# A hybrid encoder step on one Trainium2 core: VectorE's place for the routing chain in the mixing phase

## The chip, the cores and the metric

The program runs on one NeuronCore of a Trainium2 chip. Its engines run beside each other and each takes its instructions strictly in order: TensorE (PE; its weight loads are PEld), VectorE (DVE), ScalarE (ACT), GpSimd (POOL), and SyncE (SP), which here only issues DMAs. The metric is the device time of one execution in microseconds (us). The kernel before took 3588.89 us (median of 3 runs, 3588.49 to 3590.18).

## The reference, cut to what matters

One layer of a streaming encoder on 4096 prompt frames (one stream) and 8 running streams of 16 frames. RMSNorm and one input projection feed two head groups: a gated linear recurrence (RG-LRU) and a gated-delta group of 4 heads, worked in chunks. Their outputs are joined and projected, the residual is added, and a router with 4 groups of 8 experts follows. The parts that matter here:

```python
    lmat = jnp.where(strict, jnp.einsum('bhid,bhjd->bhij', kb, k) * decay, 0.0)
    t_inv = lax.linalg.triangular_solve(eye + lmat, ...)      # inverse of a lower triangle
    u = t_inv @ (v * beta[..., None])
    w = t_inv @ (kb * jnp.exp(gc)[..., None])
    v_new = u - w @ S
    attn = jnp.einsum('bhid,bhjd->bhij', q, k) * decay
    o = (q * jnp.exp(gc)[..., None]) @ S + attn @ v_new
...
    o = rmsnorm(o, gdn_ng) * silu(z)                          # "the normalised output"
    mixed = jnp.concatenate([out_a, o], axis=-1)
    x = x + mixed @ w_out
...
    g_logit = (xf @ rg_w + rg_b)                              # 4 groups
    grp = jnp.argmax(g_logit, axis=-1)
    p_grp = softmax(g_logit)[grp]
    e_logit = (xf @ re_w + re_b).reshape(-1, 4, 8)[grp]       # the 8 experts of that group
    top_v, top_i = lax.top_k(e_logit, 2)
    wts = jax.nn.softmax(top_v, axis=-1) * p_grp
```

## The kernel before, in words

The kernel has three phases one after the other: the input projection (about 0 to 1290 us of the span), the mixing (about 1290 to 2510 us) and the experts. Only the mixing phase, the function mix_phase, is touched.

The mixing works on 33 tiles of 128 frames: 32 of the prompt and one (the last) with the 8 running streams. It is software-pipelined. The table MIX is a list of steps such as `R.r1.dve`: a stage letter, the name of the step, the engine. One iteration walks once through the list, and each engine issues those steps of it that carry its name, in the list's order. What a step needs from another engine it awaits by semaphore, and an engine that waits in one step issues nothing behind it. So a row of the list never means "together"; only the order of the steps of one engine counts, and the semaphores.

In iteration i (from -9 to 33) the stages work on different tiles:

- E, F and H on tiles i+9, i+8 and i+7: squares and small factors of the keys and queries, the triangle G (step `F.G`) and the masked scores (`H.QK` on TensorE, `H.AT` on VectorE, `H.ATm` on GpSimd). E ends with `E.fsc` on VectorE: eight tiny instructions (L1522 to L1533) that make the factors of the tile and store them in st_all. They are read as sc two stages on.
- X on tile i+1: the inverse of the triangle is built up in levels of 16, 32 and 64 rows. A level is `X.W..` on TensorE, `X.I..` on VectorE (the sum with the identity, into WI; at level 64 only a copy), `X.T..` (or, at the last level, `X.Z64`) on TensorE from WI, and copies of the results on ScalarE (`X.T..c`, `X.Z..c`).
- Y on tile i: state, output, the normalised output (`Y.on` on VectorE, transposed by `Y.oT` on TensorE and multiplied in `Y.mx`, halved into fp16 parts by `Y.mh` on ScalarE and `Y.ml` on VectorE), and the output projection (`Y.outA0` to `Y.outA3`, `Y.outB0` to `Y.outB7`, on TensorE).
- R on tile i-1: residual, second norm, and the router. `R.lg` on TensorE makes the scores, `R.r0` on VectorE takes them out of PSUM. `R.r1` on VectorE (L1674 to L1694) is the routing chain: thirteen instructions of 1 to 8 columns, with a drain between most, that find the group, select its eight scores and find the best two. `R.rx` on ScalarE (L1396, L1397) takes two exponentials of what R.r1 leaves, `R.r3` on VectorE (L1698 to L1711) makes weights and one-hot rows, `R.rk` on TensorE counts them and `R.off` on VectorE makes the places for the scatter of Q.
- V is VectorE's inversion of the 16-row blocks for four tiles at once, in two parts, in two of every four iterations. It sits behind R.r3 and ahead of R.off.

So iterations 1 to 23 have all stages; 24 and 25 the first without E and then without F; 26 to 32 have only X (to 31), Y and R; iterations -9 to -1 have E, F and H alone (the prologue).

GpSimd's own list, in the stretch looked at: the level masks `X.B..` (L1445), `R.h2` (L1469, the second norm's scaled rows), `Y.ro` (L1453 to L1457, the factors that Y.on needs), `X.B64`, and `H.ATm` (L1424), which waits for H.AT.

The instructions in the code: R.r1's goh is

```python
    nc.vector.tensor_tensor(goh[:, :], col("iota", 0, NGR), gid[:, 0:1].to_broadcast([P, NGR]), ALU.is_equal)
```

with both inputs in SBUF, and the last level on TensorE starts with

```python
    elif n == "Z64":
        pe.wait_ge(*at("I64", t))
        pe.wait_ge(*at("Z32c", t))
```

Of the kernel before, what the change touches and what calls it, by code (L numbers as in the profile page):

```python
# [707 lines left out]
Y.dS.pe Y.AV.pe Y.o.dve Y.so.act Y.ro.pool  # L708
R.hT0.pe R.hT1.pe R.hc0.dve R.hc1.dve
X.W16.pe X.I16.dve Y.S.dve F.dec.pe F.DT.act  # L710
R.lg.pe R.r0.dve X.T16.pe X.T16c.act R.r1.dve
F.KK.pe X.B64.pool
Y.outA0.pe X.Z16.pe X.Z16c.act R.sh.act R.rx.act
X.W32.pe X.I32.dve F.G.dve Y.on.dve E.fsc.dve Y.outA1.pe
X.T32.pe X.T32c.act H.QK.pe H.AT.dve Y.oT.pe H.ATm.pool Q.scd.pool
X.Z32.pe X.Z32c.act Y.mx.dve Y.mh.act X.W64.pe X.I64.dve Y.outA2.pe Y.ml.dve
X.Z64.pe X.Z64c.act Y.outA3.pe R.r3.dve
Y.outB0.pe Y.outB1.pe R.rk.pe V.v.dve R.off.dve
Y.outB2.pe Y.outB3.pe Y.outB4.pe Y.outB5.pe Y.outB6.pe Y.outB7.pe X.fh.act X.fl.dve
# [1599 lines left out]
```

## Time and profile before

| what | value |
|---|---|
| median of 3 runs | 3588.89 us |
| the profiled execution's own time | 3602.5 us |
| its span, first to last instruction | 3600.4 us |
| busy: PE, DVE, ACT, POOL | 86%, 59%, 43%, 22% of the span |
| mean granted clock of TensorE | 0.935 |
| from 1600 to 1800 us (some six tiles of the mixing) | PE busy 188.54 us, DVE 142.87, ACT 87.83, POOL 102.26; granted clock 1.00 |

Busy time is what an engine spends in instructions; a wait for a semaphore is not counted. On VectorE an instruction that is held up after it has started shows as a long one instead. A line of the timeline is one instruction or a short run of the same, with start, length, engine, line of the program, operation, output and inputs; square brackets give the idle time ahead of it and what ended it. Successive instructions on VectorE overlap by some 0.07 us at their ends, and matmuls by more, so that the starts say more than the lengths.

### The profile page before, as it was taken

To read this page: it belongs to the slowest core of one execution; us is meant where nothing else is said; L and a number is where in the kernel's file an instruction comes from. 1 tells how busy PE (TensorE), PEld (TensorE's weight loads), DVE (VectorE), ACT (ScalarE), POOL (GpSimd) and SP (SyncE) were. 2 spreads that over 40 slices of the span, in tenths; PEclk is the share of its full clock that TensorE was granted. 3 is DMA by queue.
4 is the path that set the end of the run, shared out by engine and by line. 5 is a ranking of instruction groups with operands and counts; after the bars stand their busy time and mean duration, and the time that the engine had idled before them with its cause. 6 is when DMAs were issued, how large, how long until landed. Compare 5 with 4: busy or idle time off the path is not lost. (4 is left out here: it accounts for less than half of the span.)

```text
span 3600.4 us, 65633 instructions
## 1 busy us (share of the span) xinstructions
PE 3106.1 (86%) x18226; PEld 1840.1 (51%) x18227; DVE 2124.0 (59%) x5319; ACT 1551.4 (43%) x3036; POOL 787.4 (22%) x1002
## 2 busy tenths in 40 slices
PE   7998898989889955999999999996799999999900
PEld 3443443434344555777777777664355555555500
DVE  5776867768687644676777776664333333333367
ACT  6565766657666522444444444441122222222222
POOL 0000000000000012455445554441111111111154
PEclk9999999999999966999999999998799999999955
DMA  5567769687785244545554454441677879984288
GB/s 157 159 218 275 270 237 321 216 314 256 244 296 203 86 128 116 153 137 154 150 154 134 138 156 138 129 118 56 212 257 249 284 242 320 321 276 155 99 312 312
DMA packets 497880, 733.44 MB, mean 204 GB/s; under 512 B 93425, under 2 KB 243537, under 8 KB 497361
## 3 DMA queue, kind: packets, MB, share of 16 engines
q1 hardware_dynamic: 414464, 497.94, 43.4%
q10 hardware_dynamic: 54288, 146.56, 10.4%
q0 software_dynamic: 28864, 86.09, 6.8%
q8 instruction: 85, 1.39, 0.2%
q14 instruction: 179, 1.46, 0.1%
HBM read 459.52 MB, written 270.92 MB: 203 GB/s over the span
## 5 line engine op out<-in xcount | busy, mean ns | idle before, releaser
L364 PE MATMUL pP<-h_hi,w_hi 128*128 128x512 f16 (+1 forms) x1728 | 628.2, 368 | 46.2 <-DVE h_lo L574 34.7
L364 PE MATMUL pP<-h_lo,w_hi 128*128 128x512 f16 (+1 forms) x1728 | 627.0, 367 | 0.0
L364 PE MATMUL pP<-h_hi,w_lo 128*128 128x512 f16 (+1 forms) x1728 | 625.7, 367 | 0.0
L1956 PE MATMUL ebank<-w_halves,rowsT_hi 128*128 x1568 | 486.5, 382 | 2.3 <-DVE rowsT_lo L2027 1.3
L626 DVE SCALAR_TENSOR_TENSOR cv<-win,cols_sb,cv 128x512 f32<-128x512 f32 (+1 forms) x432 | 305.4, 707 | 35.0 <-issue 0.4
L586 DVE SCALAR_TENSOR_TENSOR halves<-stage,halves 128x512 f16<-128x512 f32 x384 | 249.8, 685 | 94.3 <-ACT halves L435 94.0
L1956 PE MATMUL ebank<-w_halves,rowsT_lo 128*128 x784 | 299.4, 382 | 0.0
L364 PEld LDWEIGHTS pP<-h_hi,w_hi 128*128 128x128 f16 x1728 | 172.4, 100 | 244.2 <-issue 32.5
L435 ACT ACTIVATE halves<-stage 128x512 f16<-128x512 f32 x384 | 229.2, 621 | 107.9 <-DMA stage<-in_raw 75.6
L364 PEld LDWEIGHTS pP<-h_lo,w_hi 128*128 128x128 f16 x1728 | 172.4, 100 | 194.7 <-issue 23.3
L364 PEld LDWEIGHTS pP<-h_hi,w_lo 128*128 128x128 f16 x1728 | 172.2, 100 | 187.1 <-issue 10.5
L328 POOL TENSOR_TENSOR ss<-ss,eps 128x4 f32<-128x4 f32 (+1 forms) x9 | 3.7, 414 | 1153.3 <-ACT gy L417 1141.8
L1978 PE MATMUL ebank<-w_halves,guT_hi 128*128 x784 | 250.4, 381 | 2.4 <-DVE guT_lo L2033 2.4
L1956 PEld LDWEIGHTS ebank<-w_halves,rowsT_hi 128*128 128x128 f16 x1568 | 154.3, 98 | 183.1 <-issue 9.4
L1918 POOL DMA_INDIRECT rows<-h,idx x98 | 96.8, 988 | 687.7 <-PE ebank L1945 682.3
L2038 DVE SCALAR_TENSOR_TENSOR gu<-ebank,sil 128x256 f32<-128x256 f32 x98 | 41.6, 425 | 297.7 <-ACT sil L1997 297.7
L1997 ACT ACTIVATE sil<-ebank 128x256 f32<-128x256 f32 x98 | 37.6, 384 | 328.5 <-PE ebank L1956 328.5
L2043 DVE TENSOR_SCALAR yb<-ebank 128x512 f32<-128x512 f32 x98 | 67.8, 692 | 174.5 <-PE ebank L1978 174.5
L1978 PE MATMUL ebank<-w_halves,guT_lo 128*128 x392 | 149.3, 381 | 0.0
L2027 DVE SCALAR_TENSOR_TENSOR rowsT_lo<-ebank,rowsT_hi 128x512 f16<-128x512 f32 x196 | 126.4, 686 | 16.9 <-ACT rowsT_hi L1992 10.9
L1478 POOL DMA_INDIRECT table<-tid,offs x66 | 69.7, 1057 | 304.1 <-DVE offs L1730 278.3
L2001 ACT ACTIVATE guT_hi<-ebank 128x256 f16<-128x256 f32 x98 | 37.6, 384 | 224.7 <-ACTq L2011 223.6
(353 smaller groups left out, 6442.1 us busy)
## 6 DMA issues: line engine op xcount, KB each, us to landing
stage<-in_raw SPq DMA_DIRECT2D x384, 256.0 KB, 4.5
split<-halves SPq DMA_DIRECT2D x384, 256.0 KB, 4.3
w_halves<-split SPq DMA_DIRECT2D x32, 2048.0 KB, 11.3
y<-yb ACTq DMA_DIRECT2D x98, 512.0 KB, 7.2
ft<-mixin SPq DMA_DIRECT2D x33, 1280.0 KB, 8.3
mixin<-qo ACTq DMA_DIRECT2D x128, 256.0 KB, 3.9
w_halves<-split SPq DMA_DIRECT2D x32, 1024.0 KB, 6.1
xr<-in_x SPq DMA_DIRECT2D x33, 512.0 KB, 5.2
```

The lines of the kernel that those rows point to most:

```text
L364: ins = nc.tensor.matmul(pP[n % NPB][:, 0:N], w[:, k, c0:c0 + P], h[:, k, 0:N], start=(k + i == 0), stop=(k == KD - 1 and i == 2))
L435: nc.scalar.activation(halves[i % NHALF][:, 0, :], stage[:, i % NRAW, :], ACT.Copy, scale=W_SCALE).then_inc(hi_done, 1)
L586: nc.vector.scalar_tensor_tensor(halves[i % NHALF][:, 1, :], stage[:, i % NRAW, :], W_SCALE, halves[i % NHALF][:, 0, :], ALU.mult, ALU.sub ...
L626: ins = nc.vector.scalar_tensor_tensor(dst, window(c, j, stream), cw(j), dst, ALU.mult, ALU.add)
L1478: pool.indirect_dma_start(T["table"], bass.IndirectOffsetOnAxis(ap=offs[k][:, 0:1], axis=0), tid[:, 0:1], None).then_inc(ids_out, 16)
L1918: pool.indirect_dma_start(xb[p][:, :], None, T["h2"], bass.IndirectOffsetOnAxis(ap=idx[q][:, 0:1], axis=0)).then_inc(rows_in[p], 16)
L1956: ins = nc.tensor.matmul((M0, M1)[p][:, :], x[p][:, k, :], w[:, bass.ds(s, 1), k, half, :].rearrange("p a n -> p (a n)"), start=(k + i == ...
L1978: ins = nc.tensor.matmul((OA, OB)[h][:, :], g[p][:, k, :], down.rearrange("p a n -> p (a n)"), start=(k + i == 0), stop=(k == FE // P - 1 ...
L1997: nc.scalar.activation(sil[p][:, :], (M0, M1)[p][:, 0:FE], ACT.Silu, scale=PROJ).then_inc(*did(n))
L2027: nc.vector.scalar_tensor_tensor(part(xl), (TA, TB)[h][:, :], H_SCALE, part(xh), ALU.mult, ALU.subtract).then_inc(*did(n))
L2038: nc.vector.scalar_tensor_tensor(gu[p][:, :], (M0, M1)[p][:, FE:2 * FE], PROJ, sil[p][:, :], ALU.mult, ALU.mult).then_inc(*did(n))
L2043: nc.vector.tensor_scalar(yb[p][:, 512:], OB[:, :], OUT, None, ALU.mult).then_inc(*did(n))
```

## The change

Six lines of MIX become six others. The steps are the same, and none is added or dropped; all that moves is where R.r1 and E.fsc stand for VectorE and R.rx for ScalarE.

```diff
-R.lg.pe R.r0.dve X.T16.pe X.T16c.act R.r1.dve
+R.lg.pe R.r0.dve X.T16.pe X.T16c.act
 F.KK.pe X.B64.pool
-Y.outA0.pe X.Z16.pe X.Z16c.act R.sh.act R.rx.act
-X.W32.pe X.I32.dve F.G.dve Y.on.dve E.fsc.dve Y.outA1.pe
-X.T32.pe X.T32c.act H.QK.pe H.AT.dve Y.oT.pe H.ATm.pool Q.scd.pool
-X.Z32.pe X.Z32c.act Y.mx.dve Y.mh.act X.W64.pe X.I64.dve Y.outA2.pe Y.ml.dve
+Y.outA0.pe X.Z16.pe X.Z16c.act R.sh.act
+X.W32.pe X.I32.dve F.G.dve Y.on.dve Y.outA1.pe
+X.T32.pe X.T32c.act H.QK.pe H.AT.dve R.r1.dve Y.oT.pe H.ATm.pool Q.scd.pool
+X.Z32.pe X.Z32c.act Y.mx.dve E.fsc.dve Y.mh.act R.rx.act X.W64.pe X.I64.dve Y.outA2.pe Y.ml.dve
```

VectorE, a full tile of the mixing, from R.r0 (lg) to the level 32 sum (WI), before; the rows from m to dif are R.r1:

```order
 L1669 TENSOR_TENSOR lg<-bank,cols_sb 128x32
 L1674 MAX m<-gpad 128x8
 L1676 MAX_INDEX i<-m,gpad 128x8
 L1678 CAST gid<-i 128x1
 L1680 TENSOR_TENSOR goh<-cols_sb,gid 128x4
...
 L1694 TENSOR_TENSOR dif<-m8e 128x1
 L1588 TENSOR_TENSOR WI<-bank,const 128x512
```

The same place now: VectorE goes from R.r0 through the level 32 sum, G, the normalised output (onb) and the scores (ATf), and only then to R.r1:

```order
 L1669 TENSOR_TENSOR lg<-bank,cols_sb 128x32
 L1588 TENSOR_TENSOR WI<-bank,const 128x512
 L1541 SCALAR_TENSOR_TENSOR G<-bank,scf,kz 128x128 x4
 L1642 TENSOR_TENSOR onb<-ob,ro 128x512
 L1551 TENSOR_TENSOR ATf<-bank,DT 128x512
 L1674 MAX m<-gpad 128x8
```

The level 32 sum stands eleven rows earlier. Behind the scores, VectorE's order before, to the level 64 copy (WI of 64 rows) and mx_lo (Y.ml):

```order
 L1533 COPY st_all<-scf 128x28
 L1551 TENSOR_TENSOR ATf<-bank,DT 128x512
 L1646 SCALAR_TENSOR_TENSOR mx<-bank,ng,ft 128x512
 L1586 COPY WI<-bank 64x4x64
 L1650 TENSOR_TENSOR mx_lo<-mx,mx_hi 128x512
```

and now, from the last row of R.r1 on:

```order
 L1694 TENSOR_TENSOR dif<-m8e 128x1
 L1646 SCALAR_TENSOR_TENSOR mx<-bank,ng,ft 128x512
 L1522 TENSOR_TENSOR scf<-sse,rr 128x4
...
 L1533 COPY st_all<-scf 128x28
 L1586 COPY WI<-bank 64x4x64
 L1650 TENSOR_TENSOR mx_lo<-mx,mx_hi 128x512
```

Between the scores and the level 64 copy there stood mx alone; now there stand R.r1, mx and E.fsc. On ScalarE R.rx (exd) moves from ahead of three copies to behind them:

```order
 L1392 DMA h<-h2b 128x1024
-L1396 ACTIVATE exd,sg<-dif 128x4
-L1397 ACTIVATE exd<-dif 128x1
-L1329 ACTIVATE Tm<-bank 128x512
-L1339 ACTIVATE Zf<-bank 128x512
-L1377 ACTIVATE mx_hi<-mx 128x512
+L1329 ACTIVATE Tm<-bank 128x512
+L1339 ACTIVATE Zf<-bank 128x512
+L1377 ACTIVATE mx_hi<-mx 128x512
+L1396 ACTIVATE exd,sg<-dif 128x4
+L1397 ACTIVATE exd<-dif 128x1
```

TensorE's and GpSimd's orders have no difference.

## Rows read from the trace of the kernel before

**Rows 1.** Windows: stretch, length, busy (instructions) by engine, granted clock, DMA share, GB/s.

```profile
1600.00:1800.00 200.00, 188.54 (x1403) 148.16 (x1403) 142.87 (x534) 87.83 (x231) 102.26 (x135) 1.00 0.49 143
...
1256.00:1276.00 20.00, 15.14 (x263) 13.77 (x260) 15.05 (x63) 7.99 (x21) 0.00 (x0) 1.00 0.14 38
...
1320.00:1380.00 60.00, 41.56 (x203) 39.22 (x203) 30.92 (x116) 13.78 (x17) 15.97 (x9) 0.59 0.33 97
```

**Rows 2.** Waits, 1500 to 2240 us: who waited for whom, us in total, times, longest.

```profile
PE bank L1169 <- DVE WI L1588: 28.6, 22, 1.7
...
PE bank L1203 <- DVE offs L1730: 2.5, 6, 0.5
...
DVE rkf L1717 <- PE bank L1282: 23.9, 12, 2.0
```

**Rows 3.** The same waits of PE, 2250 to 2410 us.

```profile
PE bank L1169 <- DVE WI L1588: 6.2, 6, 1.4
```

**Rows 4.** Timeline of PE in one tile (W32, outA1's last, T32, QK, Z64).

```profile
1834.76 1.06 PE L1157 MATMUL bank<-Tm,B 128*128 128x128 f32 x8
...
1836.74 0.38 PE L1246 MATMUL bank<-w_out_hi,f_lo 128*128 128x512 f16 x1
1838.48 1.16 PE L1169 MATMUL bank<-WI,Zm 128*128 128x128 f32 x8 [1.36 <-DVE WI L1588]
1839.51 1.16 PE L1127 MATMUL bank<-kz 128*128 128x128 f32 x8
...
1843.48 0.67 PE L1181 MATMUL bank<-Zf,WI 64*64 64x64 f32 x8
```

**Rows 5.** Timeline of DVE in the same tile.

```profile
1831.80 0.17 DVE L1674 MAX8 m<-gpad 128x8 f32<-128x8 f32 x1
...
1832.58 2.82 DVE L1680 TENSOR_TENSOR goh<-cols_sb,gid 128x4 f32<-128x4 f32 x1
1835.32 0.14 DVE L1681 TENSOR_SCALAR gid<-gid 128x1 f32<-128x1 f32 x1
...
1837.13 0.69 DVE L1694 TENSOR_TENSOR dif<-m8e 128x1 f32<-128x1 f32 x1
1837.75 0.68 DVE L1588 TENSOR_TENSOR WI<-bank,const 128x512 f32<-128x512 f32 x1
1838.35 1.11 DVE L1541 SCALAR_TENSOR_TENSOR G<-bank,scf,kz 128x128 f32<-128x128 f32 x4
1839.38 0.67 DVE L1642 TENSOR_TENSOR onb<-ob,ro 128x512 f32<-128x512 f32 x1
1839.98 0.15 DVE L1522 TENSOR_TENSOR scf<-sse,rr 128x4 f32<-128x4 f32 x1
...
1841.07 0.69 DVE L1551 TENSOR_TENSOR ATf<-bank,DT 128x512 f32<-128x512 f32 x1
1841.68 0.74 DVE L1646 SCALAR_TENSOR_TENSOR mx<-bank,ng,ft 128x512 f32<-128x512 f32 x1
1842.45 0.43 DVE L1586 COPY WI<-bank 64x256 f32<-64x256 f32 x1
1843.18 0.69 DVE L1650 TENSOR_TENSOR mx_lo<-mx,mx_hi 128x512 f16<-128x512 f32 x1 [0.30 <-ACT mx_hi L1377]
```

**Rows 6.** Timeline of POOL in the same tile.

```profile
1833.01 2.36 POOL L1469 TENSOR_TENSOR h2b<-xn,ln_row 128x1024 f32<-128x1024 f32 x1
...
1837.09 0.72 POOL L1445 TENSOR_TENSOR B<-Gin,const 64x256 f32<-64x256 f32 x1
1841.84 1.27 POOL L1424 TENSOR_TENSOR ATf<-ATf,const 128x512 f32<-128x512 f32 x1 [4.04 <-DVE ATf L1551]
```

**Rows 7.** Timeline of PE in a late tile, which has no E, F or H.

```profile
2369.12 1.16 PE L1169 MATMUL bank<-WI,Zm 128*128 128x128 f32 x8 [1.09 <-DVE WI L1588]
...
2373.55 0.68 PE L1181 MATMUL bank<-Zf,WI 64*64 64x64 f32 x8
```

**Rows 8.** Timeline of the prologue: PE's QK; DVE's scores.

```profile
1330.59 1.55 PE L1127 MATMUL bank<-kz 128*128 128x128 f32 x8
...
1333.06 0.68 DVE L1551 TENSOR_TENSOR ATf<-bank,kz 128x512 f32<-128x512 f32 x1
```

## The prediction

> **What bounds the kernel now.** I read three views, in this order. First the windows [rows 1]: in the middle of the mixing TensorE is busy 188.54 of 200 us with the full clock, so it sets the pace and VectorE, at 142.87, does not, on the average. The reader is to see that a change of VectorE's order can only count where TensorE waits for VectorE. Then the waits of TensorE [rows 2, 3]: nearly all of its idle time there is one wait, T32 (L1169) for the level 32 sum, 28.6 us over 22 tiles and 6.2 us over 6 late ones. Together 34.8 us, which is all that moving the routing chain can win. Last the timelines of one tile, to see what else hangs on VectorE once its order is another.
>
> In that tile W32 ends at 1834.76 + 1.06 = 1835.82 [rows 4], but the sum starts at 1837.75, because R.r1 is ahead of it [rows 5]. R.r1 lasts from 1831.80 to 1837.8, and most of this is no work: goh, four columns, takes 2.82 us and ends at 1835.40, just when POOL's h2b ends (1833.01 + 2.36 = 1835.37), and dif ends at 1837.82, just when POOL's B64 ends (1837.81) [rows 5, 6]. On VectorE an instruction with both inputs in SBUF stands still while GpSimd runs a tensor operation. Without holds R.r1 is short: 0.78 from its first start to goh, some 0.15 for goh (as gid8's 0.14 shows), and from gid8's start to dif's start 1.81, with 0.15 more for dif: 2.9 us.
>
> **The change, part by part**, on this tile, in the clock of before.
>
> *The level 32 sum is early.* VectorE is free behind R.r0 and starts it when W32 has ended, at about 1835.9, and it is done at 1836.5 (0.68, of which the last 0.07 overlaps). TensorE's outA1 issues its last matmul at 1836.74 and the next can start 0.22 later, at 1836.96 (the spacing of such matmuls). So T32 starts at 1836.96, not 1838.48: 1.52 us won, and that wait is gone.
>
> *G and the normalised output.* G from 1836.5 to 1837.5 (four, 1.03 from start to start of its neighbours). It has one input in PSUM and is not held. Y.on has two in SBUF and falls into B64 (1837.09 to 1837.81): held until 1837.8, done at 1838.5. T32's and QK's eight matmuls take 0.9 to 1.0 us each (1.03 from start to start in rows 4), so QK runs from 1837.9 to 1838.95 and oT can start at 1838.8: the held Y.on costs nothing, by 0.3 us.
>
> *The scores* follow QK's end: 1839.0 to 1839.65. VectorE idles half a microsecond before them.
>
> *Then the routing chain*, 2.9 us, from 1839.75. POOL's ATm starts as the scores end (before, 1841.84 against 1841.07 + 0.69), so it runs 1839.7 to 1841.0, and goh, due at 1840.5, is held until 1841.0. R.r1 is over at 1842.9. *mx* 0.71 more (1843.55), *E.fsc* 1.09 (from 1839.98 to 1841.07 in rows 5), so 1844.6, and *the level 64 copy* 0.43: 1845.0. Before, it was done at 1842.45 + 0.43 = 1842.88.
>
> *What is late next.* Z64 on TensorE waits for that copy. Before it started at 1843.48 with 0.6 us in hand [rows 4, 5]. With T32 at 1836.96 TensorE gets to Z64 some 4.8 us later (5.00 before, less what QK's start waited), at 1841.8, and finds it blocked until 1845.05: a wait of 3.3 us in place of one of 1.36. Z64 is 1845.05 - 1843.48 = 1.57 us later than before. Behind it stand outA3 and all of outB, the whole rest of the tile, so this is path.
>
> *Behind Z64.* Y.mh on ScalarE needs only mx, so Y.ml no longer waits its 0.30 [rows 5]. R.rx, behind Y.mh, ends near 1844.7, and R.r3, behind Y.ml, starts at 1845.6: the later exponentials cost nothing; they would only if Y.mh had been late by 0.9 us. In tiles without V, VectorE waited 2.0 us for R.rk behind R.r3 (12 tiles [rows 2]), which takes up the delay: +1.57 each. In the 11 full tiles with V, R.off ended so late that TensorE's KS already waited (2.5 us over 6 tiles): there VectorE's end counts, 1845.0 - 1842.88 = 2.1, less Y.ml's 0.3, so +1.8 or a little under where it had slack: 1.75.
>
> *Late tiles.* No QK, no scores, no E.fsc. T32 at 2369.12 [rows 7] comes 1.26 us earlier, 2367.9. Y.on waits for B64 to about 2368.4 as its pattern stays, ends 2369.0; R.r1 (no ATm now) 2372.0; mx 2372.7; copy 2373.15; Z64 at 2373.2 against 2373.55: 0.35 won.
>
> *Prologue.* Without R and X there is only E.fsc behind the scores. QK ends at 1330.59 + 1.55 = 1332.14 and the scores start at 1333.06 [rows 8]; put first they start near 1332.2, and E.fsc's 1.09 follows, partly held by ATm. Some 0.2 us later per iteration; bounds -0.2 and +0.5.
>
> **The sum.** 12 x 1.57 = 18.8; 11 x 1.75 = 19.3; iterations 24 and 25, which have the scores but no E.fsc, 2 x (1.57 - 1.09) = 1.0; seven late ones -2.5; prologue 7 x 0.2 = 1.4. Together +38 us. The profiled execution took 3602.5 us (span 3600.4), so its like would be about 3640; that execution stood 13.6 us over the median of the runs, and against the median 3588.89 + 38 = 3627 us.
>
> Of the Trainium skill, "SBUF — State Buffer", section "Who interferes with whom": a VectorE instruction with two SBUF inputs and a GpSimd one that reads SBUF exclude each other, and whichever started first keeps the port for its whole length. The ends of goh and dif agree to 0.03 us. The rule speaks against this change at one point: it puts goh right behind the scores, and the scores' end also starts ATm, so the hold of some 0.5 us comes in each full tile. Were there no such hold the sum would be 25 x 0.5 = 12 us less; the bounds below hold both.
>
> **Rivals.** (1) *Faster: the new wait stays small.* TensorE's 34.8 us go, and Z64's wait is hidden as the old slack hid it. For this the work between scores and level 64 copy would have to cost less than the 1.52 won and the 0.6 in hand, in all some 2.7 with VectorE's idle half microsecond counted; it is 2.9 for R.r1 without any hold and 1.09 for E.fsc. For it: VectorE is only 71% busy and idles 2 us later in the tile. Against: that idle time is behind Z64. Time: 3589 - 35 = 3554. It decides as soon as R.r1 and E.fsc together need under 2.7 us.
>
> (2) *No change: the wait only changes its place.* If R.r1 ran at 2.9 without holds and E.fsc fell wholly into VectorE's idle time ahead, Z64 would be 1.57 - 0.5 - 1.09 = 0.0 us later: 3589. For it: the waits would be equal in size. Against: VectorE's order is fixed, so E.fsc can't fill a hole ahead of the scores.
>
> (3) *Much slower: the clock.* A wait of 3.3 us in each tile could let TensorE's granted clock fall. For it: the prologue, with TensorE busy 41.56 of 60 us, had 0.59 [rows 1], between the levels of 1.2 and 2.4 GHz. Against: 15.14 busy of 20 us had 1.00 [rows 1], and a tile would keep about 30 of 33. If 5 us of matmuls behind each wait took double, 23 x 5 = 115 us more: 3740.
>
> The Trainium skill, "TensorE: Matmul & The Clock Gate", section "What's actually happening", takes throttled for the default state and recent activity for what releases it; by that a fresh gap in each tile could bring rival 3 about, and this trace has both kinds of stretch.
>
> **How the numbers follow.** The forecast has 0.89, rival 1 0.03, rival 2 0.04, rival 3 0.04. The forecast's own bounds: below, no hold of goh (-12) and per tile 0.3 us less for overlaps that I added up too strictly (-7), so 3608; above, 0.5 us more in the 25 full tiles for further holds of R.r1's other two-input instructions and for KS in the V tiles (+13), and the prologue's 0.3 x 7 (+2), with 3 us of spread, so 3645. A measurement of this kernel can tell 0.2% (7 us) from no change. Faster 0.03, same 0.05, slower 0.92.
>
> **What would show it.** In the profile of the changed kernel TensorE's wait at L1169 for WI L1588 should be gone, and a wait at L1181 for WI L1586 should stand there, about 3.3 us in each of some 25 tiles (75 to 85 us in all) and under 1.5 us in late ones. goh should last about 0.6 us and end with ATm. The clock should be 1.00 from 1500 to 2400 us. VectorE's busy time should fall, by the shorter holds, some 23 x 2.5 = 57 us, while the kernel becomes slower. The prediction is wrong if Z64 waits under 1.5 us, if the T32 wait stays, or if the windows show a clock under 1.

## The result, and the profile after

The changed kernel took 3676.7 us (median of 4 runs, 3673.81 to 3679.42) against 3589.5 us for the kernel before (4 runs on the same chip): a ratio of 1.0241, with a 95% interval of 1.0225 to 1.0257. It is slower, as forecast, but by 87 us where the forecast had 38, and 32 us above the range's upper end. It is not rival 3's 3740 either.

The page's lines on the whole program, of the changed kernel (busy time by engine, then TensorE's granted clock in 40 slices):

```profile
PE 3138.9 (85%) x18226; PEld 1859.7 (51%) x18227; DVE 2060.3 (56%) x5319; ACT 1545.3 (42%) x3036; POOL 786.1 (21%) x1002
PEclk9999999999999857999999999999799999999955
```

VectorE has 64 us less to do (2124.0 to 2060.3), since its holds are shorter, and yet the kernel is slower. TensorE runs the same 18226 instructions and is busy 33 us longer (3106.1 to 3138.9). The same instructions with more busy time are the first sign of a clock. Forty slices hide it, since a slice is over 90 us long: in the mixing every slice but those at the phase's borders reads 9. The windows show it (stretch, length, busy by engine, granted clock, DMA share, GB/s), first the stretch of [rows 1], then nearly all of the mixing's full tiles:

```profile
1600.00:1800.00 200.00, 181.50 (x1280) 140.11 (x1280) 116.44 (x485) 77.34 (x207) 93.69 (x123) 0.93 0.43 127
1500.00:2400.00 900.00, 809.57 (x5685) 617.07 (x5685) 523.97 (x2178) 346.00 (x930) 407.62 (x540) 0.94 0.45 131
```

In 200 us there are 1280 matmul instructions instead of 1403, at a clock of 0.93 instead of 1.00.

Where TensorE waits, 1500 to 2300 us (who for whom, us in total, times, longest), where [rows 2] had 28.6 us at L1169:

```profile
PE bank L1181 <- DVE WI L1586: 78.8, 22, 3.9
```

The wait for the level 32 sum is gone and a wait for the level 64 copy has come, 3.6 us on average. The timeline of TensorE in one tile (start, duration, idle time before it in brackets) shows both, as [rows 4] does for before:

```profile
1833.66 1.06 PE L1157 MATMUL bank<-Tm,B 128*128 128x128 f32 x8
...
1835.85 1.05 PE L1169 MATMUL bank<-WI,Zm 128*128 128x128 f32 x8
1836.74 1.06 PE L1127 MATMUL bank<-kz 128*128 128x128 f32 x8
...
1840.30 0.38 PE L1246 MATMUL bank<-w_out_hi,f_lo 128*128 128x512 f16 x1
1844.14 0.98 PE L1181 MATMUL bank<-Zf,WI 64*64 64x64 f32 x8 [3.46 <-DVE WI L1586]
1845.05 0.61 PE L1246 MATMUL bank<-w_out_hi,f_hi 128*128 128x512 f16 x1
```

Before the wait an output matmul (L1246) takes 0.38 us, behind it 0.61; Z64's eight take 0.98, before the change 0.67. VectorE in the same tile, to set against [rows 5]:

```profile
1834.75 0.69 DVE L1588 TENSOR_TENSOR WI<-bank,const 128x512 f32<-128x512 f32 x1 [4.15 <-PE bank L1157]
...
1836.39 0.68 DVE L1642 TENSOR_TENSOR onb<-ob,ro 128x512 f32<-128x512 f32 x1
1837.90 0.69 DVE L1551 TENSOR_TENSOR ATf<-bank,kz 128x512 f32<-128x512 f32 x1 [0.83 <-PE bank L1127]
1838.68 0.17 DVE L1674 MAX8 m<-gpad 128x8 f32<-128x8 f32 x1
...
1839.59 0.15 DVE L1678 CAST gid<-i 128x1 f32<-128x1 uint32 x1 [0.43 <-issue]
...
1841.72 0.15 DVE L1694 TENSOR_TENSOR dif<-m8e 128x1 f32<-128x1 f32 x1
1841.79 0.75 DVE L1646 SCALAR_TENSOR_TENSOR mx<-bank,ng,ft 128x512 f32<-128x512 f32 x1
1842.45 0.15 DVE L1522 TENSOR_TENSOR scf<-sse,rr 128x4 f32<-128x4 f32 x1
...
1843.66 0.43 DVE L1586 COPY WI<-bank 64x256 f32<-64x256 f32 x1
```

R.r1 runs from 1838.68 to 1841.87 (3.2 us), mx and E.fsc follow, and the copy is done at 1844.09: it is this chain that TensorE waits for. The clock, read in two windows that begin where a wait ends, the second in a tile with V:

```profile
1844.14:1847.59 3.45, 3.45 (x15) 1.69 (x15) 1.90 (x11) 0.38 (x1) 0.00 (x0) 0.53 0.96 268
1878.70:1885.90 7.20, 6.64 (x25) 3.38 (x26) 5.48 (x28) 1.95 (x3) 0.00 (x0) 0.54 1.06 308
```

0.53 and 0.54 are, but for the edges, the lower of the two levels, 1.2 GHz. TensorE is at work without a pause in the first of them: Z64's eight and six output matmuls take 3.45 us up to the next start, where in [rows 4] they took 1.91 (from 1843.48 to the next output matmul, below). Then it is back at 1.00.

```profile
1845.39 0.38 PE L1259 MATMUL bank<-w_out_hi,mx_hi 128*128 128x512 f16 x1
```

Tile by tile (from one start of R.r0 to the next), the clock of the changed kernel is 0.95 in 13 of the 23 full tiles, 0.91 in nine, where half clock stood about twice as long, and 1.00 in the last.

### The profile page after: what moved, and what is told of

Same layout as the page of the kernel before. It is cut to its first block and busy times, and to the rows that moved or that the text cites. A ratio compares the mean times of both kernels' runs of the same rounds, so it can differ in the third digit from the quotient of the medians.

```text
span 3673.8 us, 65633 instructions
## 1 busy us (share of the span) xinstructions
PE 3138.9 (85%) x18226; PEld 1859.7 (51%) x18227; DVE 2060.3 (56%) x5319; ACT 1545.3 (42%) x3036; POOL 786.1 (21%) x1002
## 3 DMA queue, kind: packets, MB, share of 16 engines
q8 instruction: 85, 1.39, 0.2%
```

## The experiments

There are two questions. Why 87 us and not 38? The theory, A: the waits cost about what was forecast, and the rest is TensorE's clock, which falls behind the wait and stays at half for some us. Its rival, B: the rest is waiting or displaced work, and the clock is no separate cost. And the second: could the 34.8 us of [rows 2, 3] have been had in another way?

### Filling the wait

**filled** puts twelve matmuls that nobody reads into TensorE's wait, in the changed kernel; nothing else moves.

```diff
                 elif n == "Z64":
+                    if 2 <= t < last:
+                        pe.wait_ge(*at("vh", t, 1))
+                        for _ in range(12):
+                            nc.tensor.matmul(flat(YA), w_out_hi[:, 0, 0:P], w_out_hi[:, 0, 0:512], start=True, stop=True)
                     pe.wait_ge(*at("I64", t))
```

> The changed kernel, with twelve matmuls of no use (128x512 fp16, into a PSUM bank that is free there) issued by TensorE ahead of Z64, in tiles 2 to 31 of stage X: TensorE does them inside its wait of 3.46 us for the level 64 copy. They take 12 x 0.216 = 2.6 us, so about 0.9 us of the wait is left and Z64 starts when it did. Theory A (the 87 us that the change costs are some 38 of waits and some 49 of matmuls at the half clock, granted after each wait): the clock stays at 1.00 and the time falls to about 3629 us, although TensorE has more to do. Theory B (the matmuls behind Z64 are slow because of what VectorE and ScalarE do beside them, or because of the late order itself; the clock figure only goes along): the pitch of outA3 stays at 0.43 us and the time at 3677 us or more.

Measured: 3643.9 us, 1.0155 (1.0138 to 1.0172) of the kernel before. The program does more work and is 33 us faster than the changed kernel. The same stretch's window, and the wait (the edit moves later lines by 4):

```profile
1600.00:1800.00 200.00, 191.94 (x1397) 146.72 (x1395) 124.87 (x523) 79.86 (x214) 96.27 (x126) 1.00 0.48 135
```

```profile
PE bank L1185 <- DVE WI L1590: 22.0, 22, 1.3
```

The clock is 1.00 again, and 22.0 us of idle time are left of 78.8, the rest being filled. B's 3677 or more is excluded. It was 3644 and not A's 3629; one reason could be that the late tiles, whose waits are short, got the twelve matmuls too. **filled_full** leaves them out there:

```diff
-                    if 2 <= t < last:
+                    if 2 <= t < 25:
```

> As filled, the changed kernel with twelve useless matmuls ahead of Z64, but only in tiles 2 to 24 of stage X: the late tiles, whose waits are shorter than 2.6 us, have none. The period of the late tiles should fall from 30.3 to 28.5 us (some 6 us in all), the clock stay at 1.00 in the full tiles: 3644 - 6 = 3638 us. This is then the price of the waits alone, without the clock, about +49 us against the kernel before; the clock's is the rest up to 3677, about 38 us. Theory B would leave the full tiles' matmuls slow, which the first such run already did not show.

Measured: 3637.5 us, 1.0142 (1.0125 to 1.0159), as expected. This run splits the loss. The copy comes as late as in the changed kernel, but the clock doesn't fall: its 51 us over the kernel before (3586.9, measured beside it) are the waits, and the 39 us from it to the changed kernel are the clock. The changed kernel was measured beside a kernel before of 3589.5, so the two sum to 90 and not 87; by the ratios the clock's part is 36 us. By stretch, in us, each from the profiled execution's starts of R.r0 in the traces (the first row is from the mixing's first instruction to the first R.r0):

| iterations | before | filled_full | changed | waits | clock |
|---|---|---|---|---|---|
| prologue | 182.95 | 187.55 | 187.65 | +4.6 | +0.1 |
| 1 and 2 | 64.86 | 69.38 | 71.14 | +4.5 | +1.8 |
| 3 to 23 | 673.96 | 708.55 | 744.28 | +34.6 | +35.7 |
| 24 to 26 | 88.78 | 93.35 | 94.17 | +4.6 | +0.8 |
| 27 to 30 | 116.07 | 118.50 | 118.44 | +2.4 | -0.1 |
| the rest | 82.52 | 81.36 | 81.18 | -1.2 | -0.2 |

In the 21 full tiles of the third row the waits cost 1.65 us each and the clock 1.7, on average. (The profiled execution of before stood above its median by some 14 us outside the mixing, so the table is for shares, and the medians for the total.)

### Making the wait shorter

If the clock falls behind the wait, a shorter one could save more than its own length. Three kernels, each the changed one with a part put back or moved.

**fsc_back**: E.fsc again behind the normalised output.

```diff
-X.W32.pe X.I32.dve F.G.dve Y.on.dve Y.outA1.pe
+X.W32.pe X.I32.dve F.G.dve Y.on.dve E.fsc.dve Y.outA1.pe
...
-X.Z32.pe X.Z32c.act Y.mx.dve E.fsc.dve Y.mh.act R.rx.act X.W64.pe X.I64.dve Y.outA2.pe Y.ml.dve
+X.Z32.pe X.Z32c.act Y.mx.dve Y.mh.act R.rx.act X.W64.pe X.I64.dve Y.outA2.pe Y.ml.dve
```

> The changed kernel with only E.fsc put back ahead of the scores on VectorE, so that R.r1 and R.rx alone stand late. E.fsc (1.09 us) fills the 0.83 us in which VectorE waits for QK and pushes the scores by 0.26: the wait at Z64 should be 3.46 - 0.83 = 2.6 us. Theory A (a wait of 3.46 us is long enough for the clock to fall, one of 2.6 perhaps not): if the clock stays at 1.00, 3677 - 49 - 25 x 0.83 = 3607 us; if it still falls, about 3656. Theory B (time goes with the waits in proportion, no step): 3677 - 87 x 0.83/3.46 = 3656 us.

Measured: 3644.5 us, 1.0159 (1.0143 to 1.0176). TensorE's wait, and then the windows of two neighbouring tiles, of PE alone:

```profile
PE bank L1181 <- DVE WI L1586: 58.3, 22, 2.9
```

```profile
2052.54:2086.52 33.98, 31.43 (x226) 0.95 0.46 135
2086.52:2118.80 32.28, 29.74 (x226) 1.00 0.48 147
```

The wait is 2.65 us on average. Both tiles have the same 226 instructions; they are busy 31.43 us in the upper and 29.74 in the lower, 1.7 us apart. Of the 23 full tiles 22 have a clock of 0.95 or less. So behind waits of 2.65 us the clock still fell, and the run shows side by side a tile with the fall and one without; the waits in the two were alike (2.55 and 2.54 us). The time is neither A's (3607, or 3656 if the clock fell) nor B's 3656, but 12 us under the two that agree. The prologue is back too: 183.18 us against 182.95 before and 187.65 in the changed kernel, so its loss goes with E.fsc's place. With E.fsc alone moved (fsc_late, below) it is 185.25, half of the loss; what makes the other half is open.

**outa3_first**: the changed kernel with the output matmuls outA3 ahead of Z64, six matmuls that wait for nothing.

```diff
-X.Z32.pe ... X.W64.pe X.I64.dve Y.outA2.pe Y.ml.dve
-X.Z64.pe X.Z64c.act Y.outA3.pe R.r3.dve
+X.Z32.pe ... X.W64.pe X.I64.dve Y.outA2.pe Y.outA3.pe Y.ml.dve
+X.Z64.pe X.Z64c.act R.r3.dve
```

> The changed kernel with outA3 ahead of Z64 on TensorE, so that its six matmuls (1.30 us) lie inside the wait: 3.46 - 1.30 = 2.2 us of wait are left, and what follows Z64 is 1.3 us shorter. Theory A: the clock stays at 1.00 and the time is 3589 + 38 - 25 x 1.3 = 3595 us. Theory B (no step by the clock): 3677 x less 25 x 1.3 and a third of the slow matmuls: about 3630 us.

Measured: 3642.7 us, 1.0154 (1.0137 to 1.0171). The wait is 2.3 us on average (2.14 to 2.57), and the clock still fell in 18 of the 23 full tiles:

```profile
PE bank L1181 <- DVE WI L1586: 50.4, 22, 2.6
```

```profile
1785.23:1818.92 33.69, 31.49 (x226) 0.95 0.47 137
1818.92:1851.13 32.21, 29.98 (x226) 1.00 0.49 147
```

That is a miss for both texts: A had looked for the clock to stay up at this length, and it didn't; B's sum of waits alone is too small.

**fsc_back_outa3** has both edits.

> The changed kernel with both earlier edits: E.fsc ahead of the scores again and outA3 ahead of Z64. The wait at Z64 was 2.65 us with the one (clock 0.95) and 2.3 with the other (0.96); with both it should be 2.65 - 1.3 = 1.35 us, as long as the wait of the kernel before, in which the clock was 1.00. Theory A, sharpened (waits of 1.4 us cost only themselves, waits of 2.3 us and more also cost matmuls at the half clock): clock 1.00; steady tiles 33.2 - 0.8 - 1.3 = 31.1 us; about 3587 us. Theory B (a loss in proportion to the wait at every length): the two edits took 33 us each off 3677, so both take 66: 3611 us.

Measured: 3609.4 us, 1.0059 (1.0046 to 1.0072). That is 2 us from B's 3611, but not by B's mechanism of a loss in proportion: the wait is now 1.4 us on average, and the tiles divide, 14 of the 23 full ones with a clock of 1.00 and nine with 0.95. The windows of one tile of each kind, then TensorE's waits:

```profile
2031.80:2063.34 31.54, 29.97 (x226) 1.00 0.52 146
2094.89:2128.28 33.39, 31.48 (x226) 0.95 0.48 138
```

```profile
PE bank L1181 <- DVE WI L1586: 31.4, 23, 2.0
PE bank L1203 <- DVE offs L1730: 8.4, 6, 1.7
```

The tile with a clock of 1.00 takes 31.54 us, the one with 0.95 1.85 more. Of this 1.5 are TensorE's longer busy time (29.97 to 31.48); the second tile also has V. A's text, by which no tile falls at this length, missed.

The length of the one wait doesn't settle it. Here the clock fell behind six of eight waits over 1.5 us and behind three of fifteen of 1.24 to 1.33 us. In the kernel before, with waits of 1.3 us each, it stood at 1.00 [rows 1], and in the run h2_late below it stood at 1.00 in all 23 full tiles, with waits of up to 1.65 us. The second wait, at L1203 for VectorE's offs, isn't what brings the fall: the five tiles in which it was longest, 1.19 to 1.75 us, all had 1.00, and so had four of the five tiles behind them. Why the clock falls in one tile and not in another with nearly the same wait is left open.

### Each half of the change, and what holds R.r1

**fsc_late** is the kernel before with only E.fsc moved, to its place in the changed kernel.

```diff
-X.W32.pe X.I32.dve F.G.dve Y.on.dve E.fsc.dve Y.outA1.pe
+X.W32.pe X.I32.dve F.G.dve Y.on.dve Y.outA1.pe
...
-X.Z32.pe X.Z32c.act Y.mx.dve Y.mh.act X.W64.pe X.I64.dve Y.outA2.pe Y.ml.dve
+X.Z32.pe X.Z32c.act Y.mx.dve E.fsc.dve Y.mh.act X.W64.pe X.I64.dve Y.outA2.pe Y.ml.dve
```

> The kernel before with only E.fsc moved behind Y.mx, R.r1 and R.rx as they were: the other part of the change alone. In a full tile the sum of VectorE's work up to the level 64 copy is the same; the scores now wait for QK (some 0.6 us) so that the copy comes that much later and eats the 0.6 us in hand: 0 to +0.2 us a tile. In the prologue E.fsc is held by ATm, which the trace of the changed kernel shows at 0.6 us per iteration: +4.5 us. Sum: 3589 + 4.5 + 2 to 4 = 3596 us. Rival (E.fsc late costs a full tile as much as R.r1 late, 0.8 us and the clock): 3610 us or more.

Measured: 3599.9 us, 1.0039 (1.0025 to 1.0054), 13 us slower. The direction is as expected, the size is not: the text had 3596 with 4.5 us in the prologue and at most 0.2 in a full tile; the trace has 2.3 in the prologue and 0.38 in each of the 21 full tiles (681.98 us against 673.96).

```profile
PE bank L1169 <- DVE WI L1588: 24.1, 21, 1.7
PE bank L1181 <- DVE WI L1586: 18.5, 22, 1.2
```

Two waits of 1.15 and 0.84 us in nearly each tile, and the clock stayed at 1.00 in all of them. Moving the factors alone is a small loss; set beside the chain's 3.2 us it is what lifts the wait from 2.65 (fsc_back) to 3.6 us.

The second question. [rows 5, 6] say that R.r1 isn't long but held: goh until POOL's h2b ends, dif until B64 ends. So the wait at L1169 could go with R.r1 left where it was, if POOL's h2b came later. **h2_late** is the kernel before with R.h2 behind the level 64 B (and ScalarE's R.sh and R.rx, which follow h2b and R.r1, behind the level 32 copy, so that they hold nothing up).

```diff
-E.stat.pe E.sse.dve E.ex.act E.rr.pool Q.sct1.pool X.B32.pool R.h2.pool
+E.stat.pe E.sse.dve E.ex.act E.rr.pool Q.sct1.pool X.B32.pool
...
-F.KK.pe X.B64.pool
-Y.outA0.pe X.Z16.pe X.Z16c.act R.sh.act R.rx.act
+F.KK.pe X.B64.pool R.h2.pool
+Y.outA0.pe X.Z16.pe X.Z16c.act
...
-X.T32.pe X.T32c.act H.QK.pe H.AT.dve Y.oT.pe H.ATm.pool Q.scd.pool
+X.T32.pe X.T32c.act R.sh.act R.rx.act H.QK.pe H.AT.dve Y.oT.pe H.ATm.pool Q.scd.pool
```

> The kernel before, with VectorE's order as it was, but GpSimd's R.h2 (2.36 us) behind X.B64 instead of ahead of Y.ro, and ScalarE's R.sh and R.rx behind T32c. This tests the reading that the wait of before at T32 came from the hold of goh by R.h2 and not from the routing chain's own work. If so, goh lasts under 0.7 us, the level 32 sum starts when W32 ends, the wait at L1169 (34.8 us in all) vanishes, Y.on is held a little by R.h2 instead and Z64 is still not waited for: about 3554 us. Rival: the hold only moves to Y.on and E.fsc and from there to the scores and the level 64 copy, so that TensorE waits at Z64 or oT instead: 3580 to 3600 us.

Measured: 3614.4 us, 1.0075 (1.0058 to 1.0092), a clear miss. The timeline of VectorE, that of POOL, and TensorE's wait:

```profile
1829.25 0.72 DVE L1680 TENSOR_TENSOR goh<-cols_sb,gid 128x4 f32<-128x4 f32 x1
1831.71 3.00 DVE L1694 TENSOR_TENSOR dif<-m8e 128x1 f32<-128x1 f32 x1
```

```profile
1831.65 0.73 POOL L1445 TENSOR_TENSOR B<-Gin,const 64x256 f32<-64x256 f32 x1
1832.35 2.34 POOL L1469 TENSOR_TENSOR h2b<-xn,ln_row 128x1024 f32<-128x1024 f32 x1
```

```profile
PE bank L1169 <- DVE WI L1588: 31.9, 23, 1.6
```

goh is short now, 0.72, but dif, one column, takes 3.00 us and ends at 1834.71, as h2b does (1834.69). It was due when B64 had just begun, and it did not get in between B64 and h2b, which stand back to back. The hold moved to R.r1's other end. That accounts for little of the 27 us in the full tiles, where the waits at L1169 sum to 31.9 us instead of 28.6: the 21 of the table took 6 us more. Another 12 were lost in iterations 24 to 30, and 5 in the mixing's other stretches. From 25 on the wait at L1169 was 1.85 to 2.19 us each instead of 0.85 to 1.45, and in four of the seven the clock fell (0.94 or 0.95). So the fall isn't bound to Z64: here it came behind another wait, for another instruction. The first of the four had but two waits of 0.97 and 0.64 us ahead of the fall (clock 0.50 from 2228 to 2230 us):

```profile
2224.91 1.16 PE L1169 MATMUL bank<-WI,Zm 128*128 128x128 f32 x8 [0.97 <-DVE WI L1588]
2226.71 1.81 PE L1127 MATMUL bank<-kz 128*128 128x128 f32 x8 [0.64 <-DVE G L1545]
```

**h2_after_r1** adds what that calls for: h2b waits for R.r1.

```diff
                     pool.wait_ge(*at("xn", t))
+                    pool.wait_ge(*at("r1", t))
                     nc.gpsimd.tensor_tensor(h2b[:, :], xn[:, :], ln2_row[:, :], ALU.mult).then_inc(*did(n))
```

> The kernel before, with GpSimd's R.h2 behind X.B64 and waiting for R.r1 of its tile (in the run h2_late it followed B64 without a gap and held the last instruction of R.r1, dif, for 3.00 us), and ScalarE's R.sh and R.rx behind T32c. Theory A (the kernel before loses its T32 wait to GpSimd's hold on the routing chain, 2.6 us per tile, and a held VectorE instruction gets through only when GpSimd pauses): goh about 0.7 us, dif under 0.8 us, the level 32 sum at W32's end, the T32 wait (34.8 us in all) gone; the hold moves to Y.on, where 0.6 us of it costs nothing; Z64 reached without a wait: about 3555 us. Rival: Y.on and E.fsc come so late by it that the scores and the level 64 copy make TensorE wait for as long: 3580 to 3595 us.

Measured: 3560.0 us, 0.9931 (0.9918 to 0.9944): 0.7% faster than the kernel before, and the best of all versions here. The timelines of VectorE, POOL and TensorE in one tile, then the window (lines behind the added one are later by 1):

```profile
1838.21 0.73 DVE L1681 TENSOR_TENSOR goh<-cols_sb,gid 128x4 f32<-128x4 f32 x1
1841.29 0.15 DVE L1695 TENSOR_TENSOR dif<-m8e 128x1 f32<-128x1 f32 x1
1841.49 0.69 DVE L1589 TENSOR_TENSOR WI<-bank,const 128x512 f32<-128x512 f32 x1
...
1843.13 1.39 DVE L1643 TENSOR_TENSOR onb<-ob,ro 128x512 f32<-128x512 f32 x1
```

```profile
1841.61 2.36 POOL L1470 TENSOR_TENSOR h2b<-xn,ln_row 128x1024 f32<-128x1024 f32 x1 [0.27 <-DVE dif L1695]
```

```profile
1842.58 1.05 PE L1169 MATMUL bank<-WI,Zm 128*128 128x128 f32 x8
```

```profile
1600.00:1800.00 200.00, 196.18 (x1460) 153.36 (x1460) 138.26 (x567) 89.87 (x236) 100.47 (x132) 1.00 0.57 163
```

dif takes 0.15, h2b starts 0.17 us behind its end, and T32 waits for nothing. TensorE is busy 196.18 of 200 us and gets through 1460 instructions where it had 1403. POOL pays 0.27 us of idle time for that. h2b's hold now falls on the normalised output, 1.39 us instead of 0.67 in [rows 5], and costs little: TensorE waits for it in two of the tiles between 1500 and 2250 us, 1.9 us in all.

## Why the prediction was wrong, step by step

- *Where the wait goes*: right. T32's wait is gone: T32 starts 1.13 us behind the end of W32's eight, 1.14 by the prediction. Z64 waits 3.46 us in the tile worked out (3.3 predicted), and 78.8 us over 22 tiles (75 to 85 predicted).
- *R.r1's length behind the scores*: right, 3.2 us with the hold. In this tile the hold stands ahead of the CAST as 0.43 us of "issue" and not in goh (0.16); elsewhere it is in goh (0.49 us, the median). In both forms goh ends within 0.06 us behind ATm. The normalised output was not held here, since B64 ended at 1836.30 and it started at 1836.39; that had been costed at nothing either way.
- *The full tiles*: 38.1 us for 23 tiles predicted, 39.1 measured as waits.
- *VectorE's busy time*: 57 us less predicted, 64 measured.
- *The prologue*: mis-sized, +1.4 predicted, +4.6 measured. The prediction had E.fsc "partly held by ATm" and put 0.2 us per iteration on it, with 0.5 as its bound; 4.6 over seven iterations is some 0.65 each. One of its small factors is held for 1.24 us, until ATm ends, and all of VectorE's later work in the prologue stands behind it. In the changed kernel, the factor on VectorE and ATm on POOL:

```profile
1346.82 1.24 DVE L1525 TENSOR_SCALAR scf<-rr 128x4 f32<-128x4 f32 x1
```

```profile
1346.77 1.27 POOL L1424 TENSOR_TENSOR ATf<-ATf,const 128x512 f32<-128x512 f32 x1 [5.49 <-DVE ATf L1551]
```

- *The late iterations*: mis-sized. -1.5 us predicted for all of them (+1.0 for 24 and 25, -2.5 for the late ones), +5.8 measured (4.6 + 2.4 - 1.2). For iteration 24 the step that failed is the assumption that it has the middle tiles' waits. In the kernel before goh is held there for 0.86 us only:

```profile
2217.73 0.86 DVE L1680 TENSOR_TENSOR goh<-cols_sb,gid 128x4 f32<-128x4 f32 x1
```

  R.r1 was in time, TensorE didn't wait at L1169 and there was nothing to win, while the new wait came all the same; in filled_full it is

```profile
2267.35 0.67 PE L1185 MATMUL bank<-Zf,WI 64*64 64x64 f32 x8 [2.35 <-DVE WI L1590]
```

  In a late tile without V the term was right: Z64 comes 7.21 us behind the start of W32's eight instead of 7.65, and iterations 27 and 30 are each 0.5 us shorter. Iterations 28 and 29, which have V, are 2.3 and 1.1 us longer in filled_full and about as much in the changed kernel, at a clock of 1.00: there TensorE also waits for xn (1.39 us), for onb (0.88) and for offs (0.44 and 0.99), which the prediction did not count.
- *The clock*: this is the step that failed, and the largest. The check that the prediction set for itself, a clock of 1.00 from 1500 to 2400 us, fell: it is 0.94. Rival 3 named the mechanism and was given 0.04, on the strength of a row with 15.14 of 20 us busy at a clock of 1.00 [rows 1]. That row says how much TensorE worked, not how long it stood still at one time: its longest wait is 1.4 us. By the share of busy time the changed kernel is far better than it (181.50 of 200) and its clock fell. What stood ahead of the falls here was one long wait in each tile, and the longest of those in [rows 2] is 1.7 us, so that these rows could not speak for 3.3 us. Another row of the kernel before could have. Its rows of waits stop at 2410 us [rows 3], and 27 us later the same trace has a single wait of 3.08 us, for Y.ml, and the fall behind it: an output matmul goes from 0.39 to 0.63 us and back to 0.38, and the clock of the stretch is 0.63 (the second view, of TensorE alone).

```profile
2436.67 0.39 PE L1259 MATMUL bank<-w_out_hi,mx_hi 128*128 128x512 f16 x1 [3.08 <-DVE mx_lo L1650]
...
2437.55 0.63 PE L1259 MATMUL bank<-w_out_lo,mx_hi 128*128 128x512 f16 x1
...
2441.09 0.38 PE L1259 MATMUL bank<-w_out_hi,mx_lo 128*128 128x512 f16 x1
```

```profile
2436.67:2440.10 3.43, 3.43 (x13) 0.63 0.00 0
```

  That is about the length of the 3.3 us forecast, so the price could have been read from the trace. Rival 3's size was wrong too, by three times: it had 5 us more behind each of 23 waits, 115 us; measured it is 1.7 us a tile on average, together 39.

In sum the waits were under by 11 to 13 us (38 against 50, in the prologue and the late iterations), which alone would have left the time at 3638, inside the range, and the clock's 39 us were left out. The right forecast was one that bears both: a new wait of over 3 us in each tile, plus the clock behind it.

The Trainium skill, "TensorE: Matmul & The Clock Gate", section "What's actually happening", was drawn on beside rival 3: it takes throttled for the default state and recent activity for what releases it. By that rule a wait in each tile can cost twice, once as a wait and once behind it, and the runs agree for the changed kernel's waits of 3.6 us: filling them with useless matmuls takes 39 us off.

## What to carry to other kernels

Before moving work so that a wait changes place, compare the length of the single new wait with the old ones, and not only their sum, and look through the whole trace for one that is as long and for the clock behind it: here waits of 1.3 us left the clock alone, and behind waits of 2.1 to 3.9 us it fell in most tiles (18 of 23, 22 of 23 and 22 of 23 in three versions), which cost 1.7 us a tile in the changed kernel, with TensorE over 90% busy. Where a short VectorE instruction with two SBUF inputs takes long, look which GpSimd instruction ends with it, and give GpSimd a pause there (a wait for that VectorE step) rather than move VectorE's chain. And look at the first and last iterations by themselves: the wait that is to be removed may not stand there, and the new one may.

## What the runs showed of the hardware that was not expected

- TensorE's clock went to half behind waits of 2.1 us and more in most tiles, with TensorE busy for over 90% of the stretch. Half clock lasted 3.45 us in one tile shown and 7.2 us in the other. Where it fell once in a tile, the same 226 instructions were busy 31.43 us instead of 29.74.
- With waits of 1.4 us it fell in nine of 23 tiles, and with two of 0.84 and 1.15 us in each tile, in none. With waits of up to 1.65 us in another order (h2_late) it fell in none of the 23 either, so the length of a wait alone doesn't decide it.
- Useless matmuls in a wait make the program faster, by 36 to 39 us for twelve in each of 23 tiles.
- A VectorE instruction that is held by GpSimd doesn't get in between two GpSimd instructions that stand back to back: dif stood for 3.00 us across B64's end until h2b had ended, and in the kernel before goh stood across B32's end until h2b's. The Trainium skill, "SBUF — State Buffer", section "Who interferes with whom", lets whichever started first keep the port for its whole length, and the starts agree with it (B64 at 1831.65 us, dif at 1831.71). But the one that had waited longer also lost to GpSimd's next instruction, so that the hold lasted over both.
